# Index weights fetched behind two row tiles, and row transposes put between the index products

## The chip, the cores and the metric

The kernel runs on one core of one Trainium2 chip. The metric is device microseconds of one execution; lower is better. A profiled execution gives the trace that the rows below come from.

## The reference, cut to what matters

One layer of a hybrid decoder: a sparse attention group, whose keys an indexer chooses, beside a state-space group. The change touches the very beginning, up to the indexer's scores of the prompt:

```python
h = rmsnorm(x, g_pre)                       # x_prompt 1024 x 1024, x_sample 32 x 1024
q, k, v, ga, qi, ki, wi, z, xbc, dt = split_proj(h @ w_in)
qi = apply_rope(qi, cos, sin); ki = apply_rope(ki, cos, sin)
wi = wi * (N_IDX_HEADS ** -0.5)
dots = einsum('bthd,bsd->bths', qi, ki) * (D_IDX ** -0.5)
scores = einsum('bths,bth->bts', relu(dots), wi)   # then the 256 best keys of every row
```

Everything else (the projections q, k, v, gate, z, x/B/C, the bisection for the 256 best, both attentions, the scan, the output projection) follows and is not changed.

## The kernel before, in words

The program is written by hand in five instruction streams, one per engine, which wait for each other on semaphores. What stands in a stream is done in that order; nothing reorders it.

Rows are cut into nine tiles: tiles 0 to 7 are 128 rows of the prompt each, tile 8 (`NT`) is the 32 sample rows. SyncE issues the loads (line 535 on): `ident`, `g_pre` (as `grow`), the nine row tiles (line 540), the index weights `Wq` in two pieces (line 541: 584 columns, query, key and head weights; line 542: the 8 `dt` columns), then the small tables (line 544), the page table, and the weights of the q projection (`W[:, 1]`, line 548).

ScalarE squares and sums each tile (`square`, line 987). VectorE turns the sums into row scales (`row_scales`, lines 1213 to 1223), for tiles 0 to 3 and then for tiles 4 to 8, with a square root on ScalarE in the middle, and normalises the tiles (line 1229). TensorE transposes each tile in eight instructions (`x_transposes`, line 672). ScalarE copies both halves into `hT` (`hT_half`, line 993), VectorE one half of tiles 0 and 1 (line 1237).

An index product is `hT` of one tile against `Wq` (line 706, for the sample line 710). ScalarE takes it out of PSUM (line 1033), VectorE applies the rotary angles (line 1261 on), TensorE transposes the result in five instructions (`idx_transposes`, lines 689 to 695), and ScalarE copies that into `QIT` and `KIT` (lines 1014, 1021). TensorE's stream is: transposes of tiles 0 to 4, product of tile 0, transposes of tiles 5 to 8, then product t and index transposes of tile t - 1, with the sample last. Behind them come the bias products (lines 726, 728), which VectorE copies out and SyncE stores, and the 48 score units (block and head, line 750), two at a time, with two steps of the q projection (line 735) behind each of the first pairs. ScalarE applies the ReLU (line 1059) and VectorE weighs and sums (line 1287).

Of the kernel before, what the change touches and what calls it, by code (L numbers as in the profile page):

```python
# [28 lines left out]
ALU = mybir.AluOpType  # L29
# [3 lines left out]
P = 128  # L33
# [98 lines left out]
def build(nc, i, o):  # L132
# [14 lines left out]
    with ExitStack() as ctx:  # L147
# [198 lines left out]
        s_first = sem("s_first")  # L346
        s_hC = sem("s_hC")
# [104 lines left out]

        BLOCKS = list(range(FIRST_SEL, NT))
# [68 lines left out]
        with nc.Block() as block:  # L522
            @block.sync
            def _(sp):
# [10 lines left out]
                loads = [loads[0], loads[-1]] + loads[1:-1]  # L535
                for n, (dst, src) in enumerate(loads):
                    if n == 2:
                        for t in range(NT + 1):
                            x_t = i["x_prompt"][0, t * P:(t + 1) * P, :] if t < NT else i["x_sample"].rearrange("b t d -> (b t) d")
                            sp.dma_start(xt[0:rows(t), t, :], x_t).then_inc(s_x[t], 16)  # L540
# [3 lines left out]
                    sp.dma_start(dst, src).then_inc(s_first if n < 2 else s_const, 16)  # L544
# [75 lines left out]
                for n in range(2):  # L620
                    sp.wait_ge(s_xbc_stored[n], 16 * 4)
                    sp.wait_ge(s_ki_stored[n], 16 * len(range(n, NT + 1, 2)))
# [6 lines left out]
            def _(pool):  # L629
                for t in range(NT + 1):  # L630
                    pool.wait_ge(s_rope, 5 * (t + 1))
                    dst = o["kidx_prompt"][0, 0, t * P:(t + 1) * P, :] if t < NT else o["kidx_sample"][0].rearrange("b t d -> (b t) d")
                    pool.dma_start(dst, X[t % 2][0:rows(t), 8, :]).then_inc(s_ki_stored[t % 2], 16)
# [29 lines left out]
            def _(pe):  # L663
                pe.wait_ge(s_first, 32)
                def x_transposes(t):
                    m, pair = rows(t), 2 * t if t < 4 else 4 + 2 * (t % 2)
                    pe.wait_ge(s_xn, t + 1)
                    if t >= 4:
                        pe.wait_ge(s_hA, t - 1)
                        pe.wait_ge(s_hC, t - 3)  # L670
# [5 lines left out]
                for t in range(5):  # L676
                    x_transposes(t)
                pe.wait_ge(s_hB, 2)
                pe.wait_ge(s_w[0], 16)
                pe.wait_ge(s_wsm, 16)  # L680

                def idx_transposes(t):
                    m = rows(t)
                    pe.wait_ge(s_rope, 5 * (t + 1))
                    if t >= 2:
                        pe.wait_ge(s_idx_T_out, 2 * (t - 1))
                    if t < NT:
                        for c in range(4):
                            pe.transpose(ps[:, 4 + t % 2, c * P:(c + 1) * P],
                                         X[t % 2][:, 2 * c:2 * c + 2, :].rearrange("p h d -> p (h d)"), ident[:, :])  # L690
                    else:
                        for h in range(H):
                            pe.transpose(ps[:, 4 + t % 2, h * m:(h + 1) * m],
                                         QD[:, h, :, :].rearrange("p c d -> p (c d)"), ident[0:m, 0:m])
                    pe.transpose(ps[:, 6 + t % 2, 0:m], KD[0:m, t % 2].rearrange("p c d -> p (c d)"),
                                 ident[0:m, 0:m]).then_inc(s_idx_T, 1)

                for t in range(NT + 1):
                    m, pair = rows(t), 2 * (t % 2)
                    if t >= 2:  # L700
                        pe.wait_ge(s_idx_out, 4 * (t - 1))
# [11 lines left out]
                    if t == 0:  # L713
                        for n in range(5, NT + 1):
                            x_transposes(n)
                        pe.wait_ge(s_hA, NT + 1)
                        pe.wait_ge(s_hC, NT - 1)
                    if t:
                        idx_transposes(t - 1)
                idx_transposes(NT)  # L720


                pe.wait_ge(s_idx_zero, 2)
                pe.wait_ge(s_idx_T_out, 2 * NT + 3)
                pe.wait_ge(s_const, 16 * 16)
                pe.matmul(ps[0:H, 6, 0:384], relb[:, :], hots[:, 0:384], start=True, stop=True)
                for t in range(TD):
                    ins = pe.matmul(ps[:, 7, H * t:H * t + H], hots[:, 384 + P * t:512 + P * t], relb[:, :], start=True, stop=True)
                ins.then_inc(s_bias_sums, 1)
# [10 lines left out]
                pe.wait_ge(s_bias_tables, 2)  # L740
                for u in range(0, NU, 2):
                    n, h = UNITS[u]
                    if u >= 2:
                        pe.wait_ge(s_relu, u - 1)
                    L = (n + 1) * P
                    for c in range(0, L, 512):
                        w = min(512, L - c)
                        for e in range(2):
# [3 lines left out]
                            if c + w == L:  # L752
                                ins.then_inc(s_dot, 1)
                    early_steps(*STEPS[u // 2])

# [224 lines left out]
            def _(act):  # L980
                act.wait_ge(s_ini, 1)
                def square(t):
                    m = rows(t)
                    act.wait_ge(s_x[t], 16)
                    if t >= 2:
                        act.wait_ge(s_sq, t - 1)
                    nc.scalar.activation(relu[t % 2][0:m, :], xt[0:m, t, :], ACT.Square,
# [1545 lines left out]
```

## Time and profile before

| | |
|---|---|
| timed runs, us | 1106.95 median of 3 (1106.45 to 1118.82) |
| profiled execution, us | 1115.88, span of its instructions 1114.1 |
| busy, us (share of the span) | TensorE 1000.4 (90%), VectorE 765.3 (69%), ScalarE 492.6 (44%), GpSimd 268.2 (24%) |
| mean granted TensorE clock | 0.94 |

In the rows below, PE is TensorE's matrix work and PEld its weight loads, DVE is VectorE, ACT ScalarE, POOL GpSimd, SPq the queue of SyncE. Times count from the start of the span. A row of the timeline merges neighbouring instructions of one kind: start, length, engine, line, operation, tiles, count, and in brackets how long the engine had been idle and what ended that.

### The profile page before, as it was taken

Reading aid. Unit: us, or ns where it says so; the run is one execution under the profiler, and the core shown is the slowest. Engines: PE = TensorE matmul, PEld = TensorE weight load, DVE = VectorE, ACT = ScalarE, POOL = GpSimd, SP = SyncE. Lnnn points to the kernel's source line nnn. Section 1 sums busy time; section 2 is a strip of 40 time slices with the busy share of each in tenths; the row PEclk is TensorE's granted clock in tenths of the full one; section 3 lists DMA queues with packets and bytes.
Section 4 is the critical chain, followed back from the end, with each engine's and each line's share of the span. In section 5 each row is a group of like instructions: output and inputs, shape, how many; then the busy total and the mean of one; then the engine's idle time right before and its main releaser. Section 6 shows DMA issues by size and latency. Waiting matters only on the chain. (4 is left out here: it accounts for less than half of the span.)

```text
span 1114.1 us, 13515 instructions
## 1 busy us (share of the span) xinstructions
PE 1000.4 (90%) x4687; PEld 535.6 (48%) x4687; DVE 765.3 (69%) x1542; ACT 492.6 (44%) x866; POOL 268.2 (24%) x271
## 2 busy tenths in 40 slices
PE   3998988899999998999999967788988888899997
PEld 3775333444444444444444544455556555444442
DVE  5122477568988998999997538998997856632322
ACT  5212364337877877125454526655664222110110
POOL 0000000000000000005423347875662574302000
PEclk9998999999999999998999975888999988899999
DMA  8201202402112121124000457655447776616200
GB/s 294 83 4 74 91 10 89 162 10 94 61 60 94 55 91 48 68 98 159 39 33 35 143 160 233 207 161 142 133 122 246 225 261 218 219 57 189 81 38 24
DMA packets 67224, 128.46 MB, mean 115 GB/s; under 512 B 10372, under 2 KB 28220, under 8 KB 66644
## 3 DMA queue, kind: packets, MB, share of 16 engines
q1 hardware_dynamic: 55636, 85.31, 22.7%
q0 software_dynamic: 11520, 42.29, 12.5%
q8 instruction: 37, 0.61, 0.2%
q14 instruction: 31, 0.25, 0.1%
HBM read 103.23 MB, written 24.35 MB: 115 GB/s over the span
## 5 line engine op out<-in xcount | busy, mean ns | idle before, releaser
L838 PE MATMUL ps<-WA,hT 128*128 128x512 f32 x448 | 195.0, 597 | 0.3 <-ACTq L1082 0.3
L1350 DVE TENSOR_SCALAR_CACHE_REDUCE R<-scores,bracket 128x512 f16<-128x512 f32 (+4 forms) x160 | 151.9, 1010 | 1.5 <-DVE bracket L1346 0.5
L838 PEld LDWEIGHTS ps<-WA,hT 128*128 128x128 f32 x448 | 85.4, 191 | 107.3 <-issue 107.3
L648 POOL TENSOR_TENSOR WK<-WK,pt 128x512 f16<-128x512 f16 x32 | 48.1, 1515 | 357.1 <-DVE WK L1394 357.1
L1097 ACT ACTIVATE XB<-XB,bracket 32x4100 f16<-32x4100 f32 x32 | 118.7, 3710 | 13.9 <-DVE bracket L1345 13.9
L889 PE MATMUL ps<-hT,WA 128*128 128x512 f32 x256 | 115.3, 606 | 0.0
L889 PEld LDWEIGHTS ps<-hT,WA 128*128 128x128 f32 x256 | 48.5, 194 | 58.8 <-issue 58.6
L1709 POOL DMA_INDIRECT hT<-in_cache_k,row_index x64 | 68.8, 1074 | 10.6 <-issue 8.3
L706 PE MATMUL ps<-WA,hT 128*128 128x296 f32 x256 | 65.2, 413 | 1.0 <-ACT hT L993 1.0
L2232 DVE TENSOR_TENSOR XB<-hT,QIT 128x512 f32<-128x512 f32 x64 | 58.5, 952 | 9.9 <-DMA QIT<-out_proj 5.0
L1773 PE MATMUL ps<-WA 64*128 64x512 f32 (+3 forms) x192 | 48.7, 619 | 16.8 <-DVE nmx L2309 16.2
L2193 ACT ACTIVATE R<-ps 128x1024 f32<-128x1024 f32 (+1 forms) x9 | 9.2, 1023 | 119.7 <-PE ps L2058 119.7
L1720 POOL TENSOR_TENSOR R<-scores,WK 128x256 f32<-128x256 f32 (+1 forms) x64 | 47.2, 738 | 48.7 <-DVE nmx L2309 38.0
L2058 PE MATMUL ps<-WA,XB 128*128 128x512 f32 x128 | 58.1, 608 | 0.0
L1709 POOL DMA_INDIRECT hT<-in_cache_v,row_index x48 | 52.7, 1098 | 20.5 <-issue 11.1
L2433 DVE TENSOR_SCALAR rope_sb<-rope_sb 128x1 f32<-128x1 f32 (+2 forms) x11 | 1.7, 152 | 80.2 <-ACT R L2193 79.3
L2058 PE MATMUL ps<-hT,R 128*128 128x512 f32 x128 | 56.7, 595 | 0.0
L960 PE MATMUL ps<-WA,hT 128*128 128x512 f32 x128 | 56.2, 593 | 0.0
L706 PEld LDWEIGHTS ps<-WA,hT 128*128 128x128 f32 x256 | 48.0, 190 | 15.3 <-ACT hT L993 1.1
L2309 DVE CUSTOM_DVE_ANT_0 R<-ps,R 128x128 f32<-128x128 f32 (+7 forms) x64 | 45.7, 747 | 9.2 <-PE ps L1773 9.0
L1287 DVE SCALAR_TENSOR_TENSOR scores<-WK,WI,scores 128x384 f32<-128x384 f32 (+5 forms) x42 | 40.0, 952 | 17.1 <-ACT WK L1059 14.9
L1059 ACT ACTIVATE WK<-ps 128x384 f32<-128x384 f32 (+5 forms) x48 | 34.1, 756 | 36.1 <-PE ps L750 28.9
(394 smaller groups left out, 1765.3 us busy)
## 6 DMA issues: line engine op xcount, KB each, us to landing
WA<-in_w_in SPq DMA_DIRECT2D x7, 2048.0 KB, 8.3
XB<-in_x_prompt SPq DMA_DIRECT2D x16, 512.0 KB, 7.0
QIT<-out_proj SPq DMA_DIRECT2D x32, 256.0 KB, 3.7
out_proj<-QIT SPq DMA_DIRECT2D x28, 256.0 KB, 2.0
XB<-out_proj SPq DMA_DIRECT2D x6, 1024.0 KB, 10.5
xbc_t<-R SPq DMA_DIRECT2D x8, 528.0 KB, 3.0
out_y_prompt<-R SPq DMA_DIRECT2D x8, 512.0 KB, 3.0
XB<-xbc_t SPq DMA_DIRECT2D x1, 2560.0 KB, 12.5
```

The lines of the kernel that those rows point to most:

```text
L648: nc.gpsimd.tensor_tensor(OBV[par][:, 1, :, :].rearrange("p c (b t) -> p c b t", t=TD), OB[par].rearrange("p c (b t) -> p c b t", t=TD), p ...
L706: ins = pe.matmul(ps[:, pair + a, 0:NIDX // 2], lhsT, Wq[:, k, a * NIDX // 2:(a + 1) * NIDX // 2], start=(k == 0), stop=(k == KT - 1))
L838: ins = pe.matmul(ps[0:m, n % 3, :], hT[:, k, t * P:t * P + m], W[:, buf, k, :], start=(k == 0), stop=(k == KT - 1))
L889: pe.matmul(ps[:, bank, 0:w], lhsT, hT[:, k, c:c + w], start=(k == 0), stop=(k == KT - 1))
L960: ins = pe.matmul(ps[0:m, t % 3, :], hT[:, k, t * P:t * P + m], W[:, 1, k, :], start=(k == 0), stop=(k == KT - 1))
L1097: nc.scalar.activation(sjunk, SS, ACT.Sign, bias=nmid[0:NS, 6:7], accum_out=cnt[0:NS, 6:7]).then_inc(s_signs, 1)
L1350: V.tensor_scalar(junk[:, offs[n]:offs[n] + L], SC[:, offs[n]:offs[n] + L], mid[:, k:k + 1], None, ALU.is_ge, ALU.add, accum_out=cnt[:, k: ...
L1709: pool.indirect_dma_start(G[n % NG] if n < LATE else G2[n % NG], None, table, bass.IndirectOffsetOnAxis(ap=IDX[:, half, q:q + 1], axis=0))\
L1720: nc.gpsimd.tensor_tensor(MB[par][:, fw:L], SC[:, offs[n] + fw:offs[n] + L], near[:, h, 2 * P - nw:2 * P], ALU.add).then_inc(s_mask_bias, 1)
L1773: ins = pe.matmul(ps[:, 2 * e + c // 512, 0:w], qT[rws, h // 2, n * P:(n + 1) * P], kT[rws, h // 2, c:c + w], start=True, stop=True)
L2058: ins = pe.matmul(ps[0:m, pair + a, :], lhsT, wo2[k // 4][:, k % 4, 512 * a:512 * a + 512], start=(k == 0), stop=(k == KT - 1))
L2232: V.tensor_tensor(prod[half], G[n % NG], qbc[q % 2], ALU.mult).then_inc(s_G_used, 1)
```

## The change

The tiles are taken in the order 0, 1, 8 (sample), 2, 3, 4, 5, 6, 7 (`ORDER`). SyncE loads tile 0, `ident`, tile 1, `grow`, the 584 columns of `Wq`, then the other seven tiles with the rotary table between them, then the rest. The 8 `dt` columns are loaded from GpSimd's queue. Row scales are computed in three groups: tiles at places 0 and 1, 2 to 4, 5 to 8. TensorE transposes two tiles, and then puts the transposes of the tile two places ahead behind each index product. The bias products stand behind the eighth product. The index transposes of the last tile stand behind the first pair of score units.

```diff
+        ORDER = (0, 1, NT, 2, 3, 4, 5, 6, 7)
+        SCALE_GROUPS = ((0, 2), (2, 5), (5, NT + 1))
+        def idx_outs(p):
+            return 4 * (p + 1) + 2 * (p >= 2)
+        def idx_T_outs(p):
+            return 2 * (p + 1) + (p >= 2)
...
-                        sp.dma_start(Wq[:, :, 0:NIDX - H], w_v[:, :, C_QI:C_QI + NIDX - H]).then_inc(s_w[0], 16)
-                        sp.dma_start(Wq[:, :, NIDX - H:NIDX], w_v[:, :, C_DT:C_DT + H]).then_inc(s_wsm, 16)
...
+                load_tile(0)
+                load(*loads[0], s_first)
+                load_tile(1)
+                load(*loads[-1], s_first)
+                sp.dma_start(Wq[:, :, 0:NIDX - H], w_v[:, :, C_QI:C_QI + NIDX - H]).then_inc(s_w[0], 16)
+                for t in ORDER[2:6]:
+                    load_tile(t)
+                for n in (8, 9):
+                    load(*loads[n], s_rope_in)
+                for t in ORDER[6:]:
+                    load_tile(t)
+                for n in (1, 2, 3, 4, 5, 6, 7, 10, 11, 12, 13, 14):
+                    load(*loads[n], s_const)
...
+                pool.dma_start(Wq[:, :, NIDX - H:NIDX], w_v[:, :, C_DT:C_DT + H]).then_inc(s_wsm, 16)
...
+                def idx_project(p):
+                    t = ORDER[p]
+                    m, pair = rows(t), 2 * ((p + 1) % 2)
+                    pe.wait_ge(s_hA, p + 1)
+                    if p < 2:
+                        pe.wait_ge(s_hB, p + 1)
+                    else:
+                        pe.wait_ge(s_hC, p - 1)
+                        pe.wait_ge(s_idx_out, idx_outs(p - 2))
...
+                x_transposes(0)
+                x_transposes(1)
+                pe.wait_ge(s_w[0], 16)
+                pe.wait_ge(s_wsm, 16)
+                for p in range(NT + 1):
+                    idx_project(p)
+                    if p + 2 <= NT:
+                        x_transposes(p + 2)
+                    if p:
+                        idx_transposes(p - 1)
+                    if p == NT - 1:
+                        bias_sums()
...
+                    if u == 0:
+                        pe.wait_ge(s_idx_out, idx_outs(NT))
...
+                    if u == 0:
+                        pe.wait_ge(s_idx_T_out, idx_T_outs(NT - 1))
                     early_steps(*STEPS[u // 2])
+                    if u == 0:
+                        pe.wait_ge(s_bias_tables, 2)
+                        idx_transposes(NT)
...
+                square(0)
+                square(1)
+                row_root(0)
+                square(2)
                 hT_half(0, 0, s_hA)
                 hT_half(1, 0, s_hA)
+                square(3)
+                square(4)
+                row_root(1)
+                for p in range(5, NT + 1):
+                    square(p)
+                row_root(2)
...
-                act.wait_ge(s_bias_stored, 16)
                 for u, (n, h) in enumerate(UNITS):
...
+                row_scales(0, *SCALE_GROUPS[0])
+                normalise(0)
+                normalise(1)
...
+                for n in (1, 2):
+                    row_scales(n, *SCALE_GROUPS[n])
+                    for p in range(*SCALE_GROUPS[n]):
+                        normalise(p)
...
+                dve.wait_ge(s_rope_in, 32)
+                for p, t in enumerate(ORDER):
```

SyncE's queue of loads at the start of the program, before (`XB` holds the row tiles, `WA` the weights, `QIT` at first `grow`):

```order
L544 DMA ident_sb<-in_ident 128x128
L544 DMA QIT<-in_g_pre 128x1024
L540 DMA XB<-in_x_prompt 128x1024 x8
L540 DMA XB<-in_x_sample 32x1024
L541 DMA WA<-in_w_in 128x8x584
L542 DMA WA<-in_w_in 128x8x8
L544 DMA upto_sb<-in_upto 128x128
```

The same queue now:

```order
L556 DMA XB<-in_x_prompt 128x1024
L551 DMA ident_sb<-in_ident 128x128
L556 DMA XB<-in_x_prompt 128x1024
L551 DMA QIT<-in_g_pre 128x1024
L562 DMA WA<-in_w_in 128x8x584
L556 DMA XB<-in_x_sample 32x1024
L556 DMA XB<-in_x_prompt 128x1024 x3
L551 DMA rope_sb<-in_rope 128x8x64
```

The weights moved from behind all nine tiles to behind two; the transfer of 8 columns left the queue.

TensorE from its first instruction, before (`ident_sb,XB` are row transposes, `WA,hT` index products, `ident_sb,WK` and `ident_sb,KD` index transposes):

```order
L672 MATMUL ps<-ident_sb,XB 128x128 x40
L706 MATMUL ps<-WA,hT 128x296 x16
L672 MATMUL ps<-ident_sb,XB 128x128 x24
L672 MATMUL ps<-ident_sb,XB 128x32 x8
L706 MATMUL ps<-WA,hT 128x296 x16
L689 MATMUL ps<-ident_sb,WK 128x128 x4
L695 MATMUL ps<-ident_sb,KD 128x128
```

TensorE from its first instruction, now:

```order
L706 MATMUL ps<-ident_sb,XB 128x128 x16
L742 MATMUL ps<-WA,hT 128x296 x16
L706 MATMUL ps<-ident_sb,XB 128x32 x8
L742 MATMUL ps<-WA,hT 128x296 x16
L706 MATMUL ps<-ident_sb,XB 128x128 x8
L719 MATMUL ps<-ident_sb,WK 128x128 x4
L725 MATMUL ps<-ident_sb,KD 128x128
L746 MATMUL ps<-WA,hT 32x148 x32
```

Sixteen transposes instead of forty stand ahead of the first product, and the sample's product is the third.

TensorE where the index products end and the score units (`KIT,QIT`) begin, before:

```order
L710 MATMUL ps<-WA,hT 32x148 x32
L689 MATMUL ps<-ident_sb,WK 128x128 x4
L695 MATMUL ps<-ident_sb,KD 128x128
L693 MATMUL ps<-ident_sb,WK 128x32 x8
L695 MATMUL ps<-ident_sb,KD 128x32
L726 MATMUL ps<-R,relb 8x384
L728 MATMUL ps<-relb,R 128x8 x4
L750 MATMUL ps<-KIT,QIT 128x384 x2
L735 MATMUL ps<-WA,hT 128x512 x2
```

The same place now:

```order
L755 MATMUL ps<-R,relb 8x384
L757 MATMUL ps<-relb,R 128x8 x4
L742 MATMUL ps<-WA,hT 128x296 x16
L719 MATMUL ps<-ident_sb,WK 128x128 x4
L725 MATMUL ps<-ident_sb,KD 128x128
L799 MATMUL ps<-KIT,QIT 128x384 x2
L778 MATMUL ps<-WA,hT 128x512 x2
L719 MATMUL ps<-ident_sb,WK 128x128 x4
L725 MATMUL ps<-ident_sb,KD 128x128
L799 MATMUL ps<-KIT,QIT 128x384 x2
```

The bias products (lines 755, 757) stand ahead of the last product, and the last index transposes stand between two pairs of score units.

## Rows read from the trace of the kernel before

**Rows 1.** Windows by stage: length, busy PE PEld DVE ACT POOL, PEclk, DMA share, GB/s.

```profile
0.00:24.85 24.85, 7.33 (x40) 7.12 (x41) 11.12 (x25) 15.61 (x28) 0.20 (x4) 1.00 0.95 319
37.78:97.39 59.61, 59.61 (x258) 46.01 (x259) 11.07 (x35) 9.83 (x41) 4.00 (x7) 1.00 0.01 5
97.39:104.10 6.71, 3.70 (x81) 3.06 (x79) 3.88 (x12) 3.23 (x14) 0.88 (x2) 1.00 0.01 5
104.10:114.20 10.10, 7.68 (x20) 3.70 (x19) 1.15 (x4) 2.28 (x5) 1.20 (x2) 0.50 0.55 210
```

**Rows 2.** DMA issues, each of the first 8 us: KB each, us from issue to landing.

```profile
ident_sb<-in_ident SPq DMA_DIRECT2D x1, 64.0 KB, 1.8
QIT<-in_g_pre SPq DMA_DIRECT2D x1, 512.0 KB, 4.6
XB<-in_x_prompt SPq DMA_DIRECT2D x1, 512.0 KB, 5.5
...
XB<-in_x_sample SPq DMA_DIRECT2D x1, 128.0 KB, 11.2
...
WA<-in_w_in SPq DMA_DIRECT2D x1, 2336.0 KB, 17.2
WA<-in_w_in SPq DMA_DIRECT2D x1, 32.0 KB, 16.9
```

**Rows 3.** Timeline of the first 24 us: start, us, engine, line, tiles, count.

```profile
0.74 0.38 SPq L544 DMA_DIRECT2D ident_sb<-in_ident  x1
...
1.65 4.56 SPq L540 DMA_DIRECT2D XB<-in_x_prompt  x8
...
6.25 0.44 SPq L540 DMA_DIRECT2D XB<-in_x_sample  x1
6.74 0.42 SPq L541 DMA_DIRECT2D WA<-in_w_in  x1
7.20 5.40 SPq L542 DMA_DIRECT2D WA<-in_w_in  x1
...
12.64 6.80 SPq L544 DMA_DIRECT2D upto_sb<-in_upto  x1
...
18.36 1.04 ACT L987 ACTIVATE WK<-XB 32x1024 f32<-32x1024 f32 x1
...
19.40 0.56 ACT L993 COPY hT<-ps 128x512 f32<-128x512 f32 x1
...
21.12 0.16 DVE L1213 TENSOR_SCALAR stat<-stat 128x5 f32<-128x5 f32 x1
...
22.58 6.06 DVE L1229 SCALAR_TENSOR_TENSOR XB<-XB,stat,QIT 128x1024 f32<-128x1024 f32 x5
```

**Rows 4.** Groups by form, TensorE, 16.5 to 22 us: busy us, mean ns.

```profile
L672 PE MATMUL ps<-ident_sb,XB 128*128 128x128 f32 x26 | 5.7, 421 | 16.6 <-DVE XB L1229 16.6
```

**Rows 5.** Timeline of TensorE, first product to the third pair of units.

```profile
24.85 8.14 PE L706 MATMUL ps<-WA,hT 128*128 128x296 f32 x32
...
32.83 1.91 PE L672 MATMUL ps<-ident_sb,XB 128*128 128x128 f32 x16
...
46.37 8.14 PE L706 MATMUL ps<-WA,hT 128*128 128x296 f32 x32
...
54.89 8.14 PE L706 MATMUL ps<-WA,hT 128*128 128x296 f32 x32
...
97.60 2.22 PE L710 MATMUL ps<-WA,hT 128*32 128x148 f32 x64
...
105.92 1.43 PE L726 MATMUL ps<-R,relb 32*8 32x384 f32 x2 [1.59 <-issue]
...
107.29 1.87 PE L728 MATMUL ps<-relb,R 32*128 32x8 f32 x8
...
114.82 0.92 PE L750 MATMUL ps<-KIT,QIT 64*128 64x384 f32 x4
...
117.58 0.92 PE L750 MATMUL ps<-KIT,QIT 64*128 64x384 f32 x4
```

More of the change, by code:

```diff
@@ L346, in build @@
         s_first = sem("s_first")
+        s_rope_in = sem("s_rope_in")
         s_hC = sem("s_hC")
@@ L664, in _, with x_transposes @@
                 pe.wait_ge(s_first, 32)
[L665 to L670, printed above, removed]
+                def x_transposes(p):
+                    t = ORDER[p]
+                    m, pair = rows(t), 6 if p == 1 else 4
+                    pe.wait_ge(s_xn, p + 1)
+                    if p == 2:
+                        pe.wait_ge(s_hA, 1)
+                        pe.wait_ge(s_hB, 1)
+                    if p >= 3:
+                        pe.wait_ge(s_hA, p)
+                        pe.wait_ge(s_hC, p - 2)
                     for k in range(KT):
@@ L674, in x_transposes, with idx_transposes @@
                     ins.then_inc(s_xT, 1)
[L676 to L686, printed above, removed]
+                def idx_transposes(p):
+                    t, par = ORDER[p], (p + 1) % 2
+                    m, (q_bank, k_bank) = rows(t), (6, 7) if p < NT else (1, 5)
+                    pe.wait_ge(s_rope, 5 * (p + 1))
+                    if 1 <= p < NT:
+                        pe.wait_ge(s_idx_T_out, idx_T_outs(p - 1))
@@ L694, in idx_transposes @@
                                          QD[:, h, :, :].rearrange("p c d -> p (c d)"), ident[0:m, 0:m])
-                    pe.transpose(ps[:, 6 + t % 2, 0:m], KD[0:m, t % 2].rearrange("p c d -> p (c d)"),
+                    pe.transpose(ps[:, k_bank, 0:m], KD[0:m, par].rearrange("p c d -> p (c d)"),
                                  ident[0:m, 0:m]).then_inc(s_idx_T, 1)
[L698 to L701, printed above, removed]
+                def idx_project(p):
+                    t = ORDER[p]
+                    m, pair = rows(t), 2 * ((p + 1) % 2)
[5 more added lines that the diff above has]
+                        pe.wait_ge(s_idx_out, idx_outs(p - 2))
@@ L981, in _, with square @@
                 act.wait_ge(s_ini, 1)
[L982 removed]
+                def square(p):
+                    t = ORDER[p]
                     m = rows(t)
                     act.wait_ge(s_x[t], 16)
[L985 to L990 removed]
+                    if p >= 2:
+                        act.wait_ge(s_sq, p - 1)
+                    nc.scalar.activation(relu[p % 2][0:m, :], xt[0:m, t, :], ACT.Square,
+                                         accum_out=ss[0:m, p:p + 1]).then_inc(s_sq, 1)
@@ L996, in _ @@
-                for t in range(4):
-                    square(t)
-                act.wait_ge(s_ms, 2)
-                nc.scalar.activation(rstd[:, 0:4], rec[:, 0:4], ACT.Sqrt).then_inc(s_sqrt, 1)
-                for t in range(4, NT + 1):
-                    square(t)
+                                   ps[:, (6 if p == 1 else 4) + a, 0:4 * m].rearrange("p (k r) -> p k r", k=4)).then_inc(done, 1)
+                square(0)
+                square(1)
+                row_root(0)
+                square(2)
@@ L1002, in _ @@
                 hT_half(0, 0, s_hA)
                 hT_half(1, 0, s_hA)
-                act.wait_ge(s_ms, 4)
-                nc.scalar.activation(rstd[:, 4:NT + 1], rec[:, 4:NT + 1], ACT.Sqrt).then_inc(s_sqrt, 1)
-                for t in range(2, NT + 1):
-                    hT_half(t, 0, s_hA)
-                    hT_half(t, 1, s_hC)
-                def idx_evac(t):
-                    m = rows(t)
-                    act.wait_ge(s_idx_T, t + 1)
+                square(3)
+                square(4)
@@ L1255, in _ @@
+                dve.wait_ge(s_rope_in, 32)
+                for p, t in enumerate(ORDER):
+                    m, par = rows(t), (p + 1) % 2
+                    x = X[par][0:m]
                     A, B = ropeA[0:m], ropeB[0:m]
```

175 lines of the change are left out of this document (91 added, 84 removed).

## The prediction

> **What bounds the kernel now.** I read the windows by stage first, then the landing times of the first transfers, then the timeline of the opening. In every view the reader should look for the place where TensorE, the busiest engine, does not work, since the change only reorders the first 115 us. The windows show three such places [rows 1]. Up to 24.85 us TensorE works 7.33 us, while the DMA engines are busy to 0.95: the stage is one of loading, and the last thing to land is the index weights, at 6.74 + 17.2 = 23.9 us, with the `dt` columns at 7.20 + 16.9 = 24.1 [rows 2, 3]; the first product starts at 24.85 [rows 5]. From 37.78 to 97.39 us TensorE is busy without a gap, 59.61 of 59.61 us. Then the sample tile, last in the order, drags its chain of copies, rotation and transposes behind it: 3.70 of 6.71 us busy, and from 104.10 to 114.20 us a granted clock of 0.50, the lower of the two levels [rows 1]. So the stage costs what the weights' arrival costs, plus TensorE's own work, plus the tail. I measure it to one mark, the first product of the second pair of units, at 114.82 us [rows 5]. Behind it the streams do the same as before and wait for one another alone, so I take the rest as moved along unchanged.
>
> **When the first product can start now.** The mean time of a tile in the queue comes from tile 0, landed at 1.65 + 5.5 = 7.15 us, and the sample, landed at 6.25 + 11.2 = 17.45: 10.3 us for 7.25 tiles of 512 KB, 1.42 each [rows 2, 3]. The weights took 23.94 - 17.45 = 6.5, with the `dt` columns inside that. Now the queue begins with tile 0. `ident`, first before, landed at 0.74 + 1.8 = 2.5; the other 448 KB of a tile are 1.24 more, so tile 0 lands at 3.8 at best. Then `ident` 0.2, tile 1 1.4, `grow` 1.4, weights 6.5, sample 0.35: 13.7 us. But `grow` landed 4.6 us after its issue against 1.8 for `ident`, 2.8 later instead of 1.24 [rows 2]: something at the start, the first transfers or this broadcast itself, cost 1.6. I count that once and take 15.3; the ends are 13.7 (never) and 16.9 (for tile 0 and for `grow`).
>
> The sample's landing counts because ScalarE's stream is square of places 0 and 1, root, square of the sample, and only then `hT_half` of tiles 0 and 1. From the sample's landing it is one square (1.04 from start to start) and one copy of 0.56 [rows 3], with 0.2 for two handovers: 17.1 us. Row scales, normalising and transposes of tiles 0 and 1 are done by about 15, well inside. So **the first product starts at 17.1**, between 15.5 and 18.7, instead of 24.85.
>
> **TensorE's work from there to the mark.** A product takes 32.83 - 24.85 = 7.98 us up to the next instruction, and with the index transposes 54.89 - 46.37 = 8.52, so 0.54 for these [rows 5]. Eight products are 63.8; the sample's 2.2; seven sets of row transposes at up to 0.95 (16 in 1.91) 6.5; seven sets of index transposes 3.8; bias products at full clock half of 1.43 + 1.87, 1.65. That is 78.0 to the end of the last product. The seam to the units: the first pair waits until ScalarE has emptied the banks, at most one tile's evacuation, 9.83 / 7 = 1.4 us [rows 1]; a pair with its q steps is 117.58 - 114.82 = 2.76 [rows 5]; the last index transposes 0.54. That is 4.7. **Sum 82.7**. Of all this only the order is new, and the gaps of the old tail are gone: the sample's chain has 60 us to hide under the later products, the bias products have VectorE's copies under the eighth product's successor, and ScalarE no longer waits for the bias store ahead of the units.
>
> **What hides the rest.** The `dt` columns cost nothing if they are there by 17.1; if not, the first rival tells the price. Behind the weights come the other tiles, six of 1.42 and the rotary table at half a tile: tile 7 lands at 15.3 + 9.2 = 24.5. Then square 1.04, row scales up to normalising 22.58 - 21.12 = 1.5, four normalisings 4 x 6.06 / 5 = 4.8 [rows 3] and one rotation 11.07 / 7 = 1.6 [rows 1], which VectorE does in this order: the first index transposes are ready at 33.4. TensorE wants them behind two products and two sets of row transposes, at about 36. The cover is 2.6 us, thin; if it fails, TensorE stands still there. GpSimd's stores of the indexer keys stand behind the `dt` load in its queue, 15 us later at the least. SyncE's bias store and sample weights move ahead with the tail; the small tables are needed only behind the second rotation, at about 36 us.
>
> **A cold start.** The first 26 transposes of before took 421 ns each, 5.7 us of them [rows 4]; later 16 run in 1.91 us, twice the pace [rows 5], though the clock column reads 1.00 in both [rows 1]. TensorE thus began at the lower level. Now 16 transposes precede a gap of some 2 us, and the first product follows. If it runs for 5.7 us at half pace, 2.85 us are lost; if the transposes have already brought the clock up, none. I take half, 1.4, because work of about 3 us stands just ahead. The Trainium skill, "TensorE: Matmul & The Clock Gate", section "What's actually happening", speaks against the change here: the throttled level is the default and activity releases it, so an earlier start after a gap is a cold one. By that rule the full 2.85 would be lost and the mark would come 1.4 later than I say; the transposes of rows 4, at half pace, agree with it.
>
> **The sum.** 17.1 + 82.7 + 1.4 = 101.2 against 114.8: **13.6 us less**. Ends: 15.5 + 82.7 = 98.2 (16.6 less) and 18.7 + 82.7 + 2.85 = 104.3 (10.5 less). The profiled execution took 1115.88 and would take 1102.3. It stood 8.9 above the median of the runs; from the median, 1106.95 - 13.6 gives **1093.4**.
>
> **Rivals.**
> - *Slower: GpSimd's small load comes last.* If its 1024 pieces of 32 bytes get through only when SyncE's queue is drained, which before was at 37.78 us (DMA share 0.01 from then on [rows 1]), the first product starts there, cold: 37.8 + 82.7 + 2.85 = 123.4, which is 8.5 more, 1115.5. It decides from 29.3 us on (114.8 - 82.7 - 2.85); below that it only eats the gain. For it: 16.9 us from issue to landing before, and the whole product waits for it. Against: on the weights' own queue it landed only 0.2 after them, so it needs little room. The Trainium skill, "DMA: Bandwidth & Descriptors", section "Queues, rings and completion order", has each DMA engine take turns between queues, by which it lands ahead of the weights; no row of before has both queues busy at once.
> - *Rows run out.* The issues behind the weights were held for 5.40 and 6.80 us before (lines 542 and 544 [rows 3]). If the tiles behind the weights are held like this, the first index transposes are ready at 33.4 + 5.4 = 38.8 or, with both, 45.6, and TensorE waits 2.8 or 9.6 us: 1096 or 1103. Against it: the DMA engines were busy to 0.95 all the while, so a held issue need not be a held transfer.
> - *More than 22 us gained.* No row gives it: the best end is 16.6. It needs the scatter of the runs, 12.4 us from lowest to highest, to fall my way, or fewer stretches at the lower clock later on.
> - *Nothing gained*, if something behind the mark waits for what has not moved. I see no such thing: every transfer behind it is issued by an engine that moves along.
>
> **How the numbers follow.** Forecast 0.67, rows run out 0.15, GpSimd's load last 0.06, over 22 us 0.08, nothing 0.04. The likeliest gives 1093.4. Its ends are 1090.4 and 1096.5; the rows rival reaches 1103; and since one run before lay 12 above the others, a median may come out some us higher, or, with luck in the clock, lower. The range **1086 to 1104** leaves out the slow rival, the top of "nothing" and the large gain. Two per cent, about what a measurement of this kernel can tell from no change, is 22.1 us: forecast, rows rival, GpSimd rival (1115.5) and nothing all lie within. Faster by over 2% 0.08, within 0.90, slower 0.02, the last out of the 0.06, for a GpSimd load later still.
>
> **What would show it.** The weights landing at about 15 and the first product at 17 (not 24) confirm the start; its length, 8 or nearer 11, decides the cold start. The `dt` load's landing decides the first rival, idle time of TensorE ahead of the first index transposes (line 719) the second. The second pair of units (line 799) should start at about 101, with a granted clock of 1.00 from 37 to 120 us. I am wrong if the mark moves by less than 8 us, or if it moves and the total does not.

## The result, and the profile after

The changed kernel takes 1098.32 us in the median of 20 runs, the kernel before 1108.07 in as many beside it. The ratio is 0.9897, with an interval of 0.9879 to 0.9914, so the change saves 11.4 us (9.5 to 13.4); it is formed from undisturbed runs alone and so is not quite the quotient of the medians. The prediction said 1093.4, between 1086 and 1104, and within 2%. The profiled execution took 1098.27 us, its span 1096.5.

Windows by stage of the changed kernel (columns as in [rows 1]); the last is the stretch in which the kernel before worked at the lower clock:

```profile
0.00:19.27 19.27, 3.65 (x16) 3.30 (x17) 5.69 (x15) 6.98 (x11) 1.28 (x5) 1.00 0.88 310
19.27:30.30 11.03, 11.03 (x32) 7.80 (x32) 6.82 (x16) 7.06 (x15) 0.00 (x0) 1.00 0.93 306
30.30:92.36 62.06, 62.06 (x363) 48.98 (x362) 17.87 (x58) 19.14 (x63) 3.83 (x7) 1.00 0.06 21
92.36:102.50 10.14, 9.66 (x43) 6.98 (x42) 1.87 (x7) 1.50 (x6) 0.54 (x1) 1.00 0.02 5
104.10:114.20 10.10, 10.10 (x34) 3.71 (x32) 3.87 (x7) 3.37 (x8) 1.02 (x1) 1.00 0.95 360
```

From the first product at 19.27 us TensorE is busy almost without a gap: the last product and the seam to the units, 92.36 to 102.50, are busy for 9.66 of 10.14 us. The ten microseconds from 104.10 on are full and at 1.00, where they stood at 7.68 of 10.10 and 0.50 [rows 1]. What still looks wrong is the second row: one product takes 11.03 us. Its clock column reads 1.00, but its instructions do not. Groups by form of that product, first from 19.2 to 25, then from 25.3 to 30.25 us (busy us, mean ns):

```profile
L742 PE MATMUL ps<-WA,hT 128*128 128x296 f32 x12 | 6.1, 700 | 3.0 <-ACT hT L1054 3.0
...
L742 PE MATMUL ps<-WA,hT 128*128 128x296 f32 x21 | 5.5, 419 | 0.0
```

The same instruction took 700 ns on average at first and 419 later, so most of the first 5.7 us ran at the lower level. The opening that leads there, from the timeline:

```profile
4.29 1.28 ACT L1042 ACT_TABLE_LOAD   x1 [4.29 <-DMA XB<-in_x_prompt]
...
7.74 1.06 ACT L1042 ACTIVATE WK<-XB 128x1024 f32<-128x1024 f32 x1 [1.02 <-DMA XB<-in_x_prompt]
...
9.72 0.17 DVE L1282 TENSOR_SCALAR stat<-stat 128x2 f32<-128x2 f32 x1 [7.85 <-DMA QIT<-in_g_pre]
...
12.66 3.65 PE L706 MATMUL ps<-ident_sb,XB 128*128 128x128 f32 x16 [12.66 <-DVE XB L1299]
...
17.36 1.05 ACT L1042 ACTIVATE WK<-XB 32x1024 f32<-32x1024 f32 x1 [6.95 <-DMA XB<-in_x_sample]
...
18.42 1.03 ACT L1054 COPY hT<-ps 128x512 f32<-128x512 f32 x2
...
19.27 11.10 PE L742 MATMUL ps<-WA,hT 128*128 128x296 f32 x32 [2.96 <-ACT hT L1054]
...
35.36 0.23 DVE L1347 COPY KD<-WK 128x128 f32<-128x128 f32 x1
```

The brackets tell the chain: tile 0 lands at 4.3, tile 1 at 7.7, `grow` at 9.7, the transposes run from 12.66 to 16.3, and then TensorE idles for 2.96 us because ScalarE, which should copy their result, waits 6.95 us for the sample and squares it first. The landings (us from issue; the weights were issued at 2.59, the sample at 3.08, the `dt` columns at 1.26):

```profile
WA<-in_w_in SPq DMA_DIRECT2D x1, 2336.0 KB, 14.2
...
QIT<-in_g_pre SPq DMA_DIRECT2D x1, 512.0 KB, 7.6
XB<-in_x_sample SPq DMA_DIRECT2D x1, 128.0 KB, 14.3
...
WA<-in_w_in POOLq DMA_DIRECT2D x1, 32.0 KB, 6.9
```

So the weights were there at 16.8 and the `dt` columns at 8.2. TensorE from the second product to the second pair of units:

```profile
30.91 8.24 PE L742 MATMUL ps<-WA,hT 128*128 128x296 f32 x32
...
39.86 0.60 PE L719 MATMUL ps<-ident_sb,WK 128*128 128x128 f32 x4
...
90.64 0.81 PE L755 MATMUL ps<-R,relb 32*8 32x384 f32 x2
91.38 1.05 PE L757 MATMUL ps<-relb,R 32*128 32x8 f32 x8
92.36 8.24 PE L742 MATMUL ps<-WA,hT 128*128 128x296 f32 x32
100.44 0.60 PE L719 MATMUL ps<-ident_sb,WK 128*128 128x128 f32 x4
...
101.62 0.92 PE L799 MATMUL ps<-KIT,QIT 64*128 64x384 f32 x4 [0.48 <-ACT DTR L1099]
102.47 1.98 PE L778 MATMUL ps<-WA,hT 128*128 128x512 f32 x4
...
104.93 0.92 PE L799 MATMUL ps<-KIT,QIT 64*128 64x384 f32 x4
```

The mark moved from 114.82 to 104.93, 9.9 us. Cut at the first product and at the row transposes behind it, that is: start 24.85 to 19.27, 5.6 less; first product 7.98 to 11.03, 3.05 more; the rest 81.99 to 74.63, 7.4 less. The experiments use the same three pieces.

### The profile page after: what moved, and what is told of

The parts are those of the page before. It is cut to its first block and busy times, and to the rows that moved or that the text cites. A ratio compares the mean times of both kernels' runs of the same rounds, so it can differ in the third digit from the quotient of the medians.

```text
span 1096.5 us, 13543 instructions
## 1 busy us (share of the span) xinstructions
PE 990.0 (90%) x4687; PEld 528.2 (48%) x4687; DVE 762.2 (70%) x1548; ACT 492.6 (45%) x867; POOL 267.3 (24%) x272
## 5 line engine op out<-in xcount | busy, mean ns | idle before, releaser
L1166 ACT ACTIVATE XB<-XB,bracket 32x4100 f16<-32x4100 f32 x32 | 118.7, 3709 | 13.3 <-DVE bracket L1421 13.3
L742 PE MATMUL ps<-WA,hT 128*128 128x296 f32 x256 | 68.4, 427 | 3.0 <-ACT hT L1054 3.0
L1849 PE MATMUL ps<-WA 64*128 64x512 f32 (+3 forms) x192 | 47.4, 605 | 16.6 <-DVE nmx L2385 15.9
L2308 DVE TENSOR_TENSOR XB<-hT,QIT 128x512 f32<-128x512 f32 x64 | 54.8, 893 | 9.0 <-DMA hT<-in_cache_k,row_index 4.9
L1363 DVE SCALAR_TENSOR_TENSOR scores<-WK,WI,scores 128x384 f32<-128x384 f32 (+5 forms) x42 | 40.0, 951 | 17.7 <-ACT WK L1128 15.5
## 6 DMA issues: line engine op xcount, KB each, us to landing
XB<-xbc_t SPq DMA_DIRECT2D x1, 2560.0 KB, 12.3
```

The lines of the kernel that those rows point to most:

```text
L742: ins = pe.matmul(ps[:, pair + a, 0:NIDX // 2], lhsT, Wq[:, k, a * NIDX // 2:(a + 1) * NIDX // 2], start=(k == 0), stop=(k == KT - 1))
L1166: nc.scalar.activation(sjunk, SS, ACT.Sign, bias=nmid[0:NS, 6:7], accum_out=cnt[0:NS, 6:7]).then_inc(s_signs, 1)
L1849: ins = pe.matmul(ps[:, 2 * e + c // 512, 0:w], qT[rws, h // 2, n * P:(n + 1) * P], kT[rws, h // 2, c:c + w], start=True, stop=True)
L2308: V.tensor_tensor(prod[half], G[n % NG], qbc[q % 2], ALU.mult).then_inc(s_G_used, 1)
```

## The experiments

Theory: the mark is the start of the first product, plus its length (which the clock sets), plus a rest that is TensorE's own work; the sample's place in ScalarE's stream holds the start. Rivals: the weights or the transposes hold the start anyway; the length belongs to the new order and not to the clock; the tail alone gave the gain. All kernels are the changed one with the edit shown. The table stands first, since every section reads from it. Its first five columns come from one profiled execution each. "Saved" is one minus the ratio, times 1108, with its interval; for e6 there is a single run. The runs e1 to e4 were on one chip, e5 to e8 on a second, e9 to e11 on a third.

| kernel | first product | its length | rest | mark | mark moved | saved in all, us |
|---|---|---|---|---|---|---|
| before | 24.85 | 7.98 | 81.99 | 114.82 | | |
| changed | 19.27 | 11.03 | 74.63 | 104.93 | 9.9 | 11.4 (9.5 to 13.4) |
| e9, changed again | 18.79 | 9.83 | 74.63 | 103.25 | 11.6 | 10.4 (6.8 to 14.1) |
| e3, front undone | 24.45 | 9.67 | 74.63 | 108.75 | 6.1 | 5.0 (0.4 to 9.4) |
| e4, tail undone | 19.61 | 10.43 | 80.99 | 111.03 | 3.8 | 7.1 (2.8 to 11.3) |
| e7, `dt` on SyncE | 20.12 | 10.95 | 74.63 | 105.70 | 9.1 | 13.3 (8.9 to 17.7) |
| e2, kept busy | 18.78 | 8.14 | 74.63 | 101.55 | 13.3 | 12.6 (8.6 to 16.7) |
| e1, copies first | 16.28 | 8.48 | 74.98 | 99.74 | 15.1 | 16.5 (8.2 to 24.7) |
| e10, copies first again | 16.29 | 8.20 | 75.21 | 99.70 | 15.1 | 15.4 (11.7 to 19.2) |
| e5, copies first, kept busy | 16.64 | 8.17 | 75.31 | 100.12 | 14.7 | 14.1 (10.5 to 17.6) |
| e6, distinct rows | 15.89 | 8.71 | 74.63 | 99.23 | 15.6 | one run, 1084.8 |
| e8, row by TensorE | 15.82 | 9.35 | 74.62 | 99.79 | 15.0 | 17.1 (12.3 to 21.8) |
| e11, row and busy | 15.29 | 8.07 | 75.10 | 98.46 | 16.4 | 16.1 (11.3 to 20.8) |

### Front undone (e3)

```diff
-                load_tile(0)
                 load(*loads[0], s_first)
-                load_tile(1)
                 load(*loads[-1], s_first)
+                for t in ORDER:
+                    load_tile(t)
                 sp.dma_start(Wq[:, :, 0:NIDX - H], w_v[:, :, C_QI:C_QI + NIDX - H]).then_inc(s_w[0], 16)
-                for t in ORDER[2:6]:
-                    load_tile(t)
+                sp.dma_start(Wq[:, :, NIDX - H:NIDX], w_v[:, :, C_DT:C_DT + H]).then_inc(s_wsm, 16)
                 for n in (8, 9):
                     load(*loads[n], s_rope_in)
-                for t in ORDER[6:]:
-                    load_tile(t)
...
-                pool.dma_start(Wq[:, :, NIDX - H:NIDX], w_v[:, :, C_DT:C_DT + H]).then_inc(s_wsm, 16)
```

> The loads in the order of before (identity, g_pre, all nine tiles, then both pieces of the weights on SyncE's queue); order of the tiles, row transposes between the products and early bias products stay. Theory: both halves of the change count; the first product starts at about 24.5, cold (11 us), and the second pair at 24.5 + 85.7 = 110.2, total about 5 us over the changed kernel and 5 under before. Rival: the front is worth nothing since the tail alone gave the gain; the second pair then stays at about 105. Other rival: the front is all; then the total is that of before.

TensorE's timeline, the first product and what follows it:

```profile
24.45 9.75 PE L738 MATMUL ps<-WA,hT 128*128 128x296 f32 x32 [5.92 <-DMA WA<-in_w_in]
34.12 0.68 PE L702 MATMUL ps<-ident_sb,XB 32*128 32x32 f32 x8
```

With the loads of before the first product waits 5.92 us for the weights and starts where it did before. The mark comes 3.8 us later than in the changed kernel. The front brought 5.2 us of start, and 1.4 of it went back in a longer product (11.03 against 9.67); even here, behind the idle 5.92 us, the product takes 1.7 more than the 7.98 of before [rows 5], where 3.0 more had been expected.

### Tail undone (e4)

```diff
-                    if p == NT - 1:
-                        bias_sums()
+                idx_transposes(NT)
+                pe.wait_ge(s_idx_T_out, idx_T_outs(NT))
+                bias_sums()
...
-                        idx_transposes(NT)
...
+                idx_evac(NT)
...
+                act.wait_ge(s_bias_stored, 16)
```

> The loads stay early; the bias products go back behind all index transposes, the last tile's index transposes back ahead of the first pair of units, and ScalarE waits for the bias store ahead of the units, as before. The sample stays third. Theory: the seam grows by a chain of rotation, transposes, copies, bias products, their copies and the store, about 6 us, and the second pair starts at 109 to 112 (the upper end if the clock falls to its lower level there); total 5 us over the changed kernel. Rival: the sample's place alone shortened the tail; then the second pair starts within 2 us of 104.93.

TensorE's timeline, the places with a gap, and under it the window from 102.70 on:

```profile
100.89 0.66 PE L719 MATMUL ps<-ident_sb,WK 128*128 128x128 f32 x4 [1.93 <-DVE KD L1339]
...
102.50 1.25 PE L755 MATMUL ps<-R,relb 32*8 32x384 f32 x2 [0.84 <-ACT KIT L1077]
103.68 1.87 PE L757 MATMUL ps<-relb,R 32*128 32x8 f32 x8
106.38 1.65 PE L799 MATMUL ps<-KIT,QIT 64*128 64x384 f32 x4 [0.83 <-DVE pbias L1345]
107.96 2.76 PE L779 MATMUL ps<-WA,hT 128*128 128x512 f32 x4
111.03 0.92 PE L799 MATMUL ps<-KIT,QIT 64*128 64x384 f32 x4 [0.31 <-ACT WK L1120]
```
```profile
102.70:109.60 6.90, 6.07 (x16) 3.15 (x15) 0.64 (x2) 0.00 (x0) 0.29 (x1) 0.51 0.81 307
```

Here the two halves of a tail's price can be read apart. The gaps are 1.93 + 0.84 + 0.83 + 0.31 = 3.9 us, against 0.48 in the changed kernel. And behind the gaps the granted clock is 0.51: the bias products, the first pair of units and its q step take 1.25 + 1.87 + 1.65 + 2.76 = 7.53 us, where the changed kernel needs 0.81 + 1.05 + 0.92 + 1.98 = 4.76. Gaps 3.4 more and clock 2.8 more are 6.2 of the 6.4 by which the rest is longer. The mark is 6.1 later. With e3 the two halves are 3.8 + 6.1 = 9.9, the whole step from before to changed, but that they meet so well is partly chance: e3's first product ends 1.3 us later than that of before, and the rest of before is 1.0 longer than that of e4, from moves that neither run undoes. TensorE's timeline of the kernel before, the places with a gap:

```profile
35.12 1.67 PE L672 MATMUL ps<-ident_sb,XB 128*128 128x128 f32 x16 [0.38 <-ACT hT L993]
37.78 8.21 PE L706 MATMUL ps<-WA,hT 128*128 128x296 f32 x32 [0.99 <-ACT hT L993]
...
103.53 0.70 PE L693 MATMUL ps<-ident_sb,WK 32*128 32x32 f32 x8 [3.01 <-DVE KD L1273]
...
109.98 1.65 PE L750 MATMUL ps<-KIT,QIT 64*128 64x384 f32 x4 [0.83 <-DVE pbias L1278]
111.56 3.32 PE L735 MATMUL ps<-WA,hT 128*128 128x512 f32 x4
```

With the 1.59 ahead of the bias products [rows 5] its gaps are 6.80 us, 2.9 more than e4's, and the four pieces at the lower clock take 1.43 + 1.87 + 1.65 + 3.32 = 8.27, 0.7 more. Against that stand three sets of row transposes fewer, 2.4 us (3.6 where the changed kernel has 6.0). Together that is 2.9 + 0.7 - 2.4 = 1.2, close to the 1.0. The largest piece, 3.01 us, is the wait for the sample's rotation, last in the order. This is read from the trace; neither the sample's place nor the early row transposes were tried by themselves.

### Copies first (e1, and again as e10)

```diff
                 row_root(0)
-                square(2)
                 hT_half(0, 0, s_hA)
                 hT_half(1, 0, s_hA)
+                square(2)
```

> ScalarE's copies of tiles 0 and 1 stand ahead of the square of the sample; nothing else changes. Theory: the first product at 19.27 us is held by the sample's landing at 17.36, through that square (1.05) and the copy, and not by the weights (landed at 2.59 + 14.2 = 16.8). Then it starts at 17.1 to 17.5, when the weights and VectorE's second copy (17.04) are there, and the second pair of units at about 103 instead of 104.93; total 2 us less. Rival: the weights or the dt columns hold it; then it starts within 0.5 us of 19.27 and nothing moves.

> The same kernel as e1_copies_first, to learn whether its 16.28 for the first product and 99.74 for the mark come back. Theory: the copies of tiles 0 and 1 no longer stand behind the sample's square, so the first product starts at 16 to 17 with the weights' landing; the mark lies between 99.5 (clock up within the first product's first microsecond) and 102 (the whole product's first 5.7 us cold), ratio 0.986, about 4 us under the changed kernel of the same call. Rival (the gain of e1 was one lucky execution): first product at 19 again, mark at 104 to 105, no difference to the changed kernel.

TensorE's timeline of e10, to the first index transposes, and the mark:

```profile
16.29 8.27 PE L742 MATMUL ps<-WA,hT 128*128 128x296 f32 x32 [0.29 <-DMA WA<-in_w_in]
24.49 0.68 PE L706 MATMUL ps<-ident_sb,XB 32*128 32x32 f32 x8
...
34.57 0.66 PE L719 MATMUL ps<-ident_sb,WK 128*128 128x128 f32 x4 [0.36 <-DVE KD L1347]
...
99.70 0.92 PE L799 MATMUL ps<-KIT,QIT 64*128 64x384 f32 x4
```

One moved line brings the start from 19.27 to 16.29, where the weights' own landing holds it. The first expectation put it at 17.1 to 17.5, at VectorE's copy of tile 1, which the product of tile 0 does not wait for, and the mark at 103. The earlier start shows the theory's place: the sample stood in the way of two copies that do not need it. The line brings more than the start: the product takes 8.2 to 8.5 us instead of 9.8 to 11.0, and it follows the row transposes after 0.29 us instead of 2.96. The mark is 3.6 us below e9, which ran on the same chip, and 5.2 below the profiled run of the changed kernel; both runs of this kernel agree within 0.04 us. It beats before by 15.4 us (11.7 to 19.2). In exchange the index transposes now wait 0.36 us for the rotation: here the cover is used up.

### TensorE kept busy (e2), and both (e5)

```diff
+                def keep_busy(n):
+                    for _ in range(n):
+                        pe.transpose(ps[:, 0, 0:P], ident[:, :], ident[:, :])
+                keep_busy(12)
                 x_transposes(0)
                 x_transposes(1)
+                keep_busy(14)
```

> TensorE transposes the identity into an unused PSUM bank, 12 times ahead of the first row transposes and 14 times behind the second ones, where it idled; extra work whose result nobody reads. Theory: the first product took 11.0 us instead of 8.0 because TensorE began at the lower clock. Then it takes 8.0 to 8.5, the second pair starts at about 102, total 3 us less. Rival: the first product is slowed by something else (weights still arriving, SBUF traffic of the DMAs at 0.95); then it still takes about 11 us and the total stays or rises by up to 0.5.

The first product of e2 in TensorE's timeline, and as a group by form (busy us, mean ns):

```profile
18.78 8.21 PE L742 MATMUL ps<-WA,hT 128*128 128x296 f32 x32 [1.42 <-ACT hT L1061]
```
```profile
L742 PE MATMUL ps<-WA,hT 128*128 128x296 f32 x32 | 8.2, 415 | 1.4 <-ACT hT L1061 1.4
```

The transposes of `ident` compute nothing that is used. The start stays with the sample, at 18.78, but the 32 instructions take 415 ns on average, and the rest is 74.63 as ever. So the length of the first product is the clock, and not the new order of the work: 2.9 us less than in the profiled run of the changed kernel, 1.7 less than in e9.

e5 has both edits (5 dummy transposes behind instead of 14).

> Both: copies of tiles 0 and 1 ahead of the sample's square, and TensorE kept busy with 12 idle transposes ahead of the row transposes and 5 behind them. Theory: the two waits are separate, so the first product starts at 16.3 and takes 8.0 to 8.3; the second pair at about 99.5, since in the run with the copies first the clock had already risen 0.6 us behind the product's start by luck of its phase. Total 1091 to 1093, 5 to 6 us under the changed kernel. Rival: the idle transposes lie in the path of the row transposes or of the product; then the second pair is later than 100.5.

Start 16.64, length 8.17, rest 75.31, with 0.46 us ahead of the first index transposes. Against copies first alone it brought nothing: the product was at 8.2 to 8.5 there already, and the 0.4 later start is the weights' landing. The total of 1091 to 1093 did not come; the median is 1096.8.

### Distinct rows (e6), and the row spread by TensorE (e8, e11)

In the changed kernel tile 1 and `grow`, 512 KB each, landed 5.4 us behind tile 0. `grow` is one row of 4 KB, read by 128 partitions. e6 is e1 with the 128 rows of tile 0, which have just been read once, in its place (it therefore scales by the wrong numbers); e8 is e1 with the row loaded once, spread by two products with a column of ones, and copied by VectorE.

```diff
-                         (grow, i["g_pre"].to_broadcast([P, D_MODEL]))]
+                         (grow, i["x_prompt"][0, 0:P, :])]
```

> As with the copies first, but grow is filled with 128 distinct rows of the prompt (same bytes) in place of 128 copies of the one row g_pre, so the normalised values are not the reference's. Theory: the broadcast itself is the slow transfer at the start (7.4 us from issue to landing, GB/s down to 167 while it runs). Then it lands 1 to 1.6 us sooner, the weights land at about 15 instead of 16.2, and the first product starts at 15 to 15.5. Rival: the slowness belongs to the start of the queue; then all landings stay within 0.4 us.

```diff
+                sp.dma_start(grow1, i["g_pre"]).then_inc(s_grow_in, 16)
                 load_tile(0)
...
-                load(*loads[-1], s_first)
...
+                for a in range(2):
+                    ins = pe.matmul(ps[:, a, :], ones1, grow1[:, 512 * a:512 * a + 512], start=True, stop=True)
...
+                V.tensor_copy(grow, ps[:, 0:2, :].rearrange("p a n -> p (a n)")).then_inc(s_grown, 1)
```

> Copies first, and the g_pre broadcast leaves the DMA queue: one row of 4 KB is loaded, TensorE multiplies it with a column of ones into two PSUM banks, VectorE copies them into grow. Theory: 512 KB of slow transfer less ahead of the weights; they land at 13 to 14 instead of 16.2, row scales no longer wait for grow, and the first product starts at 14.5 to 15.5, when the transposes are done (it may be cold for longer). Second pair at 98 to 100, total 1089 to 1092. Rival: the transposes, not the weights, hold the product then, and cold start eats the rest; the second pair stays within 0.5 of 99.7.

DMA issues of e1, then of e6, then of e8 (KB each, us from issue to landing):

```profile
WA<-in_w_in SPq DMA_DIRECT2D x1, 2336.0 KB, 13.6
...
QIT<-in_g_pre SPq DMA_DIRECT2D x1, 512.0 KB, 7.4
```
```profile
WA<-in_w_in SPq DMA_DIRECT2D x1, 2336.0 KB, 12.9
...
QIT<-in_x_prompt SPq DMA_DIRECT2D x1, 512.0 KB, 6.7
```
```profile
WA<-in_w_in SPq DMA_DIRECT2D x1, 2336.0 KB, 11.9
```

Different rows land 0.7 us sooner than one row 128 times over, and the weights behind them 0.7 sooner too; the theory of e6 said 1 to 1.6, its rival less than 0.4, so the broadcast is a part of the slow beginning and not all of it. The eight runs with the broadcast at this place land it 7.3 to 7.9 us from issue. Without the 512 KB the weights land 1.8 us sooner than in e1 (2.49 + 11.9 = 14.4 against 16.2), and in e11, below, 1.5 sooner than in e10 on the same chip (14.8 against 16.3). Neither e6 nor e8 brings the start forward by as much: it goes to 15.9 and 15.8, where the product follows the last row transpose without a gap: these (12.38 + 3.65 = 16.0 in e8's timeline, their last ends overlapping the product's start) hold it now. In e8 the product takes 9.35 us even so, at lower pace in its first part; no gap ahead of it is not yet the clock. So the rival of e8 came true, the mark stays within 0.1 of e10's, and the total of 1089 to 1092 did not come (1095.8). e6 is a single profiled run, and nothing is concluded from its total.

e11 is e8 with 30 dummy transposes ahead of the row transposes and 4 behind.

> e8_row_by_tensor with dummy transposes of ident into an unused bank, 30 ahead of the transposes of tile 0 and 4 behind those of tile 1, so that TensorE works without a gap before the first product. Theory: the transposes of tiles 0 and 1 then run at the upper level in half their time and are done by about 14.4 with the weights, the first product starts at about 14.5 and takes 8.0 to 8.3 up to the next instruction, and the mark comes at 97 to 98.5, some 2 to 3 us under e1. Rival (rows run out): the rotation of the first index product is not ready when TensorE wants it, TensorE waits 1 to 2 us ahead of the first index transposes, and the mark stays at 99.5 or more.

```profile
12.73 2.29 PE L716 MATMUL ps<-ident_sb,XB 128*128 128x128 f32 x16 [1.04 <-DVE XB L1318]
...
15.29 8.14 PE L752 MATMUL ps<-WA,hT 128*128 128x296 f32 x32
...
33.34 0.66 PE L729 MATMUL ps<-ident_sb,WK 128*128 128x128 f32 x4 [0.26 <-DVE KD L1367]
...
98.46 0.92 PE L816 MATMUL ps<-KIT,QIT 64*128 64x384 f32 x4
```

The 16 row transposes take 2.29 us instead of 3.65 and the product its full pace. The start is at 15.29, not 14.5 as expected: the normalising of the two tiles, 2.48 us on VectorE, feeds the transposes one by one. The mark is the earliest of all, 98.46, but against e10 on the same chip the total is the same, 1095.09 and 1094.77. What stands next in the way, by these rows, is VectorE: its normalising at the start and its rotation ahead of 33.34.

### The `dt` columns back on SyncE (e7)

```diff
+                sp.dma_start(Wq[:, :, NIDX - H:NIDX], ...).then_inc(s_wsm, 16)
...
-                pool.dma_start(Wq[:, :, NIDX - H:NIDX], ...).then_inc(s_wsm, 16)
```

> The changed kernel with the 8 dt columns back on SyncE's queue, right behind the other index weights. Theory: GpSimd's queue is of little use by itself; the columns land 0.2 to 1 us behind the weights, and the sample behind them about 1 us later than now, so the first product starts at 19.5 to 20.5 and the total rises by at most 1.5. Rival: SyncE is held 5.4 and 6.8 us by this load as before, the tiles behind come that much later and TensorE waits ahead of the first index transposes (39.86 now) by 3 us or more; total 4 to 10 us more.

DMA issues, the second piece of the weights; then the timeline of ScalarE and TensorE:

```profile
WA<-in_w_in SPq DMA_DIRECT2D x1, 32.0 KB, 14.2
```
```profile
18.21 1.05 ACT L1042 ACTIVATE WK<-XB 32x1024 f32<-32x1024 f32 x1 [7.32 <-DMA XB<-in_x_sample]
...
20.12 1.33 PE L742 MATMUL ps<-WA,hT 128*128 128x296 f32 x2 [3.33 <-ACT hT L1054]
```

On SyncE the columns land at 17.3, behind the weights, and the start is 0.85 us later, through the sample's landing. Four runs with the loads of the changed kernel and the sample ahead of the copies (changed, e2, e4, e9) start between 18.78 and 19.61, so 0.5 of that is beyond their scatter, and the total does not show it. The rival fell: the tiles behind bring no wait, the rest is 74.63. On GpSimd's queue the columns are there at 8.2 and hold up nothing.

### The changed kernel again (e9)

> The changed kernel itself, unaltered, timed beside the next two on one chip, to say how far its own mark and total wander. Theory (the start of the first product, its cold part and TensorE's work set the mark; what follows the mark scatters with the granted clock): first product near 19.3, mark within 1.5 us of 104.9, ratio to the kernel before 0.990. Rival (the mark itself wanders as much as the total does): the mark off by 3 us or more from 104.9.

The start was 0.5 us earlier, the product 1.2 shorter, the rest 74.63 again, the mark 1.7 earlier, just past what the theory allowed it. So most of the mark's own scatter, by this one repetition, is the clock in the first product. The two medians, 1099.05 and 1098.32, differ by less than the interval.

### Totals and marks

In all eleven comparisons that have an interval, what the mark moved lies inside it (table). That supports taking the rest of the program as moved along unchanged, but coarsely: behind the mark the profiled runs took 986 to 999 us, and e6, which works on other numbers, 984. The work there is the same, while the granted clock of that stretch goes from 0.94 (before, e3, e8, e9, e11) to 0.95 or more. The two do not go together run by run (e3 991 us at 0.94, e10 996 at 0.95), so that the clock makes the scatter is not shown. A couple of microseconds at the front are therefore seen at the mark and not in one total.

## Why the prediction came out as it did

The time lay in its range, and the mechanism held. Two of its terms did not, and both were short in the same direction: the mark, 104.93, lies beyond the forecast's own late end of 104.3, and the total beyond its 1096.5 (e9's mark of 103.25 lies inside). That the range still held it is owed to the room left for the rows rival, which did not come true, and for the scatter of the runs.

- **The start was mis-sized**: 19.27 against 17.1, beyond the upper end of 18.7. The chain named was the right one, sample, square, copy, and from landing to product it took 1.9 us against 1.8. The landing was late: 17.4 against 15.3 (16.9 at most). The prediction took 1.42 us for a tile from tiles deep in the queue of before and 1.6 for the slow beginning. In fact `grow` was in at 9.7, where that sum has 8.4, so the slow beginning cost 2.9. The other 0.8 is the weights, 7.1 instead of 6.5, and the sample, 0.6 behind them instead of 0.35. e6 shows that the broadcast has a share of 0.7 in that, e8 and e11 that the whole load costs 1.8 and 1.5 where 1.42 was reckoned; the remainder of the first 10 us was not taken apart. The transposes of tiles 0 and 1, put at about 15, ended at 16.3; that held nothing here, but they hold the start once the sample and the load are out of the way (e6, e8).
- **The cold start was mis-sized**: 3.05 us lost (1.85 in e9) against 1.4, half of the 2.85 that the prediction thought possible. e2 shows that it is the clock. The reason given for half, transposes just ahead, bears out only where no gap follows them: with 0.3 us or less between (e1, e6, e8, e10) 0.2 to 1.4 is lost, with about 3 us between (changed, e4, e7, e9) 1.9 to 3.05, with 5.9 between (e3) 1.7. The scatter within each group was not explained. The Trainium skill, "TensorE: Matmul & The Clock Gate", section "What's actually happening", has the throttled state as the default, which activity releases. By that rule the prediction gave 2.85; the profiled 3.05 and e7's 2.97 agree with it, e9's 1.85, e4's 2.45 and e3's 1.7 lie below, and e2, kept working, is back at the pace with 0.2 lost.
- **The rest was right**: 74.63 against 74.7 (82.7 less the first product), and 74.62 or 74.63 in seven runs of six kernels whose fronts differ. Its parts were each within 0.5: row transposes 6.0 instead of 6.5, index transposes 4.1 instead of 3.8, seven products 56.1 instead of 55.9, the seam 4.5 instead of 4.7. The gaps of the tail are gone, as e4 shows by bringing them back.
- **The slow rival fell**: the `dt` columns, issued at 1.26, landed at 8.2, ahead of the weights at 16.8 and long before SyncE's queue was empty (tile 7 lands at 26.5). The Trainium skill, "DMA: Bandwidth & Descriptors", section "Queues, rings and completion order", has each DMA engine take turns between queues. The trace agrees with it so far as the columns did not wait for the other queue to drain; that they passed the weights it does not show, since the weights were issued 1.3 us later.
- **Rows did not run out**, but not by the cover stated: the rotation was done at 35.6 instead of 33.4, and TensorE came for it at 39.9 instead of 36. Both were late, and the cover was 4.3 instead of 2.6. With the front tightened the rival appears: in e1, e5, e10 and e11 the rest is 0.35 to 0.68 us longer, with waits for the rotation of up to 0.46 ahead of the first index transposes.
- **The total**: 1098.3 is 4.9 above 1093.4. The mark came 3.7 late, and the median of the kernel before, over 20 runs, is 1.1 above that of the three runs it was reckoned from.

What was not seen at all is that the change left a gain lying: the order of ScalarE's stream, read correctly as the chain that sets the start, was taken as given. Two copies behind a square that they do not need cost 2.5 to 3.0 us of start and 1.6 to 2.8 of clock (e10 against e9 and against the changed kernel's profiled run).

## What to carry to other kernels

When a load is moved forward, follow the new chain once more and ask of every instruction in it whether the next one needs it; what stands between by order alone is the next change. Count a gap ahead of TensorE's work twice, once as idle time and once as the slower pace that may follow (it did behind gaps of 2.9 us and more, it did not behind 1.42 in e2, with dummy work ahead), and look for that pace in the nanoseconds of one instruction where the clock column may still read 1.00. Where totals scatter by more than the effect, measure at a mark that the edit ends at, and show with the rest of the program that it stays the same.

## What the runs showed of the hardware

- A load in which 128 partitions read the same 4 KB row took 7.4 us from issue to landing where 128 different rows took 6.7 (e1 and e6, one profiled run each; 7.3 to 7.9 in eight runs with the one row), and the 2.3 MB behind it came 0.7 later.
- SyncE needed 8.99 us to issue the two rotary loads (8.25 to 17.24 in the changed kernel's timeline), while the DMA engines moved 379 GB/s in that stretch, against 310 over the first 19.27 us. Of the row tiles issued behind, tile 7 landed at 26.5 where 24.5 was reckoned, 2.0 late, as late as the sample ahead of them (2.1): the held issue was not the held transfer.
- In the changed kernel the clock column reads 1.00 through the first product, in which the same matmul took 700 ns and then 419.
